# Moving a gating branch and half of a branch product into other stages of a fused two-block network

## The diff under test

The gating branch (VectorE's layer norm, TensorE's transposes and spatial products, ScalarE's copies) moves out of its own stage into the latent units 4, 0, 1 and 2. The loads and products of two gain rows, and the router's loads, move into the latent units too. In the recurrence the decay sums of the next (d, t) are issued ahead of the pair products of the one before, on all three engines. The second branch's product (w_branch_b_2) is cut into its four parts (tile t, half), which stand at four places of TensorE's recurrence; VectorE multiplies each by its gate there, so that the merge holds only the first branch. The weights of the two branches change their order, so that the second's are loaded first.

```diff
-        self.norm_order = ["mix", "mem", "mixed", "cross", "ctx", "ffn", "final", "lat", "rec", "cm", "post", "moe", "post2"]
+        self.norm_order = ["mix", "mem", "mixed", "cross", "ctx", "ffn", "final", "lat", "cm", "rec", "post", "moe", "post2"]
...
-        self.rec_t, self.gate_t = region(16384, GH, SEQ), region(17408, GH, SEQ)
+        self.rec_t = region(16384, GH, SEQ)
+        self.gate_t = self.normed[:, :, GW:2 * GW].rearrange("p a (b t) -> p a b t", b=2)
...
-        for name in ("w_branch_a_2", "w_branch_b_2"):
+        for name in ("w_branch_b_2", "w_branch_a_2"):
...
-    sync_gated_rows(k, sp)
+        if unit == 8:
+            sp.wait_ge(S["x_final"], NT)
+            sync_gated_row(k, sp, "g_post_mix_2")
+        if unit == 10:
+            sp.wait_ge(S["rows_gated"], 1)
+            sync_gated_row(k, sp, "g_post_ffn_2")
+        if unit == 4:
+            sync_router(k, sp)
+    sync_unit(k, sp, ("w_branch_b_2", 0))
     sync_unit(k, sp, ("w_branch_a_2", 0))
-    sync_unit(k, sp, ("w_branch_b_2", 0))
...
-        middle = {5: tensor_weigh_keys, 6: tensor_states}.get(unit)
+        middle = {5: tensor_weigh_keys, 6: tensor_states, 4: tensor_spatial_turn, 1: tensor_spatial,
+                  2: tensor_gate_turn}.get(unit)
         tensor_unit(k, pe, ("lat", unit), k.uses["lat_turn", 3].emptied, (S["left_low"], k.left_at("lat")),
                     (lambda: middle(k, pe)) if middle else None)
     tensor_recurrence(k, pe)
-    tensor_gating(k, pe)
     tensor_merge(k, pe)
...
+    tensor_turn(k, pe, "k0_turn", k.p2[:, 1], GH, (6, 7), [(S["lat_keys_ready"], 2)] * 2)
+    tensor_branch_b(k, pe, 0, 0, 3 - 2 * k.units["lat", 2].slot)
+    tensor_turn(k, pe, "k1_turn", k.p2[:, 2], GH, (6, 7), [(S["lat_keys_ready"], 4)] * 2)
+    tensor_edges(k, pe, 0)
+    tensor_factors(k, pe, 0, 0)
+    tensor_factors(k, pe, 0, 1)
+    tensor_branch_b(k, pe, 0, 1, LOCAL_LEVELS - 1)
+    tensor_pairs(k, pe, 0, 0)
+    tensor_edges(k, pe, 1)
+    tensor_factors(k, pe, 1, 0)
+    tensor_pairs(k, pe, 0, 1)
+    tensor_across(k, pe, 0)
+    tensor_factors(k, pe, 1, 1)
+    tensor_pairs(k, pe, 1, 0)
+    tensor_across(k, pe, 1)
+    tensor_branch_b(k, pe, 1, 0, LOCAL_LEVELS - 1)
+    tensor_pairs(k, pe, 1, 1)
...
+    tensor_branch_b(k, pe, 1, 1, 3)
     tensor_turn(k, pe, "rec_turn", k.normed, GH, (4, 5), [(S["rec_gated"], t + 1) for t in range(NT)])
...
+def tensor_branch_b(k, pe, t, half, b):
+    tensor_branch(k, pe, "w_branch_b_2", t, half, lambda x: k.gate_t[:, x // 2, x % 2, :], k.uses["gate_turn", 1].emptied, b)
...
+def tensor_branch(k, pe, name, t, half, left, ready, b):
+
+    unit, u = k.units[name, 0], k.use((name, t, half), b)
+    pe.wait_ge(k.emptied[b], u.n - 1)
+    pe.wait_ge(k.S[f"weights{unit.slot}_landed"], unit.landed)
+    pe.wait_ge(*ready)
+    for x in range(4):
+        mm = pe.e.matmul(k.bank[b][:, :], left(x)[:, t * P:(t + 1) * P],
+                         wide(k.slots[unit.slot])[:, x, half * UNIT:(half + 1) * UNIT], start=(x == 0), stop=(x == 3))
+    mm.then_inc(pe.up(k.filled[b]), 1)
+    unit.done = pe.last
...
+            tensor_branch(k, pe, "w_branch_a_2", t, half, lambda x: k.rec_t[:, x, :], k.uses["rec_turn", 1].emptied,
+                          2 * t + half)
...
+            scalar_spatial_loads(k, act)
+        if unit == 4:
+            scalar_spatial(k, act)
...
+        if d:
+            scalar_gate_turned(k, act)
...
+    scalar_edges(k, act, 0)
+    scalar_factors(k, act, 0, 0)
+    scalar_factors(k, act, 0, 1)
+    scalar_edges(k, act, 1)
+    scalar_factors(k, act, 1, 0)
+    scalar_across(k, act, 0)
+    scalar_factors(k, act, 1, 1)
+    scalar_across(k, act, 1)
...
+        if unit in (8, 10):
+            vector_gated_row(k, dve, (8, 10).index(unit))
+        if unit == 4:
+            vector_spatial_centered(k, dve)
+        if unit == 0:
+            vector_spatial_normed(k, dve)
...
+        if d == 0:
+            vector_spatial(k, dve)
...
+    vector_branch_b(k, dve, 0, 0)
+    vector_edges(k, dve, 0)
+    vector_factors(k, dve, 0, 0)
+    vector_branch_b(k, dve, 0, 1)
+    vector_factors(k, dve, 0, 1)
+    vector_pairs(k, dve, 0, 0)
+    vector_edges(k, dve, 1)
+    vector_factors(k, dve, 1, 0)
+    vector_pairs(k, dve, 0, 1)
+    vector_factors(k, dve, 1, 1)
+    vector_pairs(k, dve, 1, 0)
+    vector_branch_b(k, dve, 1, 0)
+    vector_pairs(k, dve, 1, 1)
+    vector_branch_b(k, dve, 1, 1)
...
+def vector_branch_b(k, dve, t, half):
+
+    u, g = k.uses["w_branch_b_2", t, half], k.p2[:, 9 + half, t, :]
+    dve.wait_ge(*u.filled)
+    dve.wait_ge(*k.uses[("lat", 9 + half), t].emptied)
+    dve.e.tensor_tensor(g, k.bank[u.b][:, :], g, ALU.mult).then_inc(dve.empties(u), 1)
...
+            dve.e.tensor_tensor(dst, k.bank[u.b][:, :], k.p2[:, 7 + half, t, :], ALU.mult).then_inc(dve.empties(u), 1)
+            dve.own()
+            dve.e.tensor_tensor(dst, dst, k.p2[:, 9 + half, t, :], ALU.add).then_inc(dve.up(S["merged_ready"]), 1)
```

More of the change, by code:

```diff
@@ L610, in sync_bias, with sync_gated_row, sync_router @@
         sp.e.dma_start(k.bias[:, :, dst_off:dst_off + width], view).then_inc(S["bias_spread"].sem, 16)
-def sync_gated_rows(k, sp):
+def sync_gated_row(k, sp, name):
+    sp.e.dma_start(k.row_g[:, :], k.a[name][0].partition_broadcast(P)).then_inc(k.S["row_g_landed"].sem, 16)
+def sync_router(k, sp):
     a, S = k.a, k.S
[L615 to L620, removed]
     sp.wait_ge(*k.uses["states", 1].filled)
@@ L987, in tensor_recurrence @@
     tensor_turn(k, pe, "q_turn", k.p2[:, 0], GH, (4, 5), q_ready)
[L988 to L1026, removed]
@@ L1040, in tensor_recurrence, with tensor_edges @@
         mm.then_inc(pe.up(k.filled[u.b]), 1)
+    tensor_branch_b(k, pe, 1, 1, 3)
     tensor_turn(k, pe, "rec_turn", k.normed, GH, (4, 5), [(S["rec_gated"], t + 1) for t in range(NT)])
-def tensor_gating(k, pe):
-    S = k.S
+def tensor_edges(k, pe, d):
+    near, far = d, 1 - d
+    first, second = DECAY_SIDES[d]
+    for h in range(GH):
+        u = k.use(("edge", d, h), 4 + h)
+        o, hs = k.bank[u.b], slice(h * P, (h + 1) * P)
+        pe.wait_ge(k.emptied[u.b], u.n - 1)
+        pe.wait_ge(k.S["lat_decay_ready"], 1)
+        pe.e.matmul(o[:, 0:2 * P], k.lf[:, d, near, hs], k.masks[:, first:second + 1, :].rearrange("p m t -> p (m t)"),
+                    start=True, stop=True)
+        pe.e.matmul(o[:, 2 * P:3 * P], k.lf[:, d, far, hs], k.masks[:, second, :], start=True, stop=True)
+        pe.e.matmul(o[:, 3 * P:4 * P], k.lf[:, d, far, hs], k.masks[:, second, :], start=True, stop=False)
+        pe.e.matmul(o[:, 3 * P:4 * P], k.lf[:, d, near, hs], k.masks[:, MASK_ALL, :], start=False, stop=True).then_inc(
+            pe.up(k.filled[u.b]), 1)
@@ new lines, in tensor_factors, with tensor_pairs @@
+def tensor_factors(k, pe, d, t):
+    for h in range(GH):
+        u = k.use(("factors", d, t, h), 4 + h)
+        pe.wait_ge(k.emptied[u.b], u.n - 1)
+        pe.e.matmul(k.bank[u.b][:, :], k.lf[:, d, t, h * P:(h + 1) * P],
+                    k.masks[:, LOCAL_LEVELS * d:LOCAL_LEVELS * (d + 1), :].rearrange("p l t -> p (l t)"),
+                    start=True, stop=True).then_inc(pe.up(k.filled[u.b]), 1)
+def tensor_pairs(k, pe, d, t):
+    pe.wait_ge(k.S["factors_ready"], NT * d + t + 1)
+    for level in range(LOCAL_LEVELS):
+        u = k.use(("pairs", d, t, level), level)
+        pe.wait_ge(k.emptied[u.b], u.n - 1)
+        for h in range(GH):
+            keys = k.key0[:, t, h, :] if level == 0 else k.factors[:, t, h, level, :]
+            mm = pe.e.matmul(k.bank[u.b][:, h * P:(h + 1) * P], keys, k.factors[:, t, h, level, :], start=True, stop=True)
+        mm.then_inc(pe.up(k.filled[u.b]), 1)
@@ new lines, in tensor_across @@
+def tensor_across(k, pe, d):
+    u = k.use(("across", d), 4 + d)
+    pe.wait_ge(k.emptied[u.b], u.n - 1)
+    pe.wait_ge(k.S["edges_ready"], d + 1)
+    for h in range(GH):
+        mm = pe.e.matmul(k.bank[u.b][:, h * P:(h + 1) * P], k.edge[d][:, h, 0, :], k.edge[d][:, h, 2, :], start=True, stop=True)
+    mm.then_inc(pe.up(k.filled[u.b]), 1)
+def tensor_branch_b(k, pe, t, half, b):
+    tensor_branch(k, pe, "w_branch_b_2", t, half, lambda x: k.gate_t[:, x // 2, x % 2, :], k.uses["gate_turn", 1].emptied, b)
@@ L1046, in tensor_gating, with tensor_spatial_turn @@
+def tensor_spatial_turn(k, pe):
     u = k.use("ws_turn", 6)
     pe.wait_ge(k.emptied[6], u.n - 1)
-    pe.wait_ge(S["spatial_landed"], 16)
+    pe.wait_ge(k.S["spatial_landed"], 16)
     for g in range(4):
@@ L1051, in tensor_gating, with tensor_spatial @@
     mm.then_inc(pe.up(k.filled[6]), 1)
-    pe.wait_ge(*u.emptied)
+def tensor_spatial(k, pe):
+    pe.wait_ge(*k.uses["ws_turn"].emptied)
     for t in range(NT):
-        u = k.use(("spatial", t), 2 + t)
+        u = k.use(("spatial", t), 4 + t)
         pe.wait_ge(k.emptied[u.b], u.n - 1)
-        pe.wait_ge(S["cm_normed"], t + 1)
+        pe.wait_ge(k.S["cm_normed"], t + 1)
         for g in range(4):
```

(221 more changed lines are left out.)

## The program it belongs to

```python
p_lat = h_lat @ w_in                 # 5632 columns: 11 units of 512
ql, fl_fwd, fl_bwd, il, gl, cml, gtl = jnp.split(p_lat, SPLIT_IDX, axis=-1)
...                                  # o: gated recurrence of q, k = 1 - f, v in both directions
a  = (rms_norm_2(o, g_out) * jax.nn.silu(g)).reshape(B, n_tok, HG_WIDTH)
u, v = jnp.split(jax.nn.gelu(cm), 2, axis=-1)
v  = layer_norm(v, ln_g, ln_b)
z  = jnp.einsum('gpq,bnqgc->bnpgc', w_s, v) + b_s
bm = u * z
ga, gb = jnp.split(gt, 2, axis=-1)
y  = jax.nn.sigmoid(ga) * (a @ w_a) + jax.nn.sigmoid(gb) * (bm @ w_b)
return y @ w_o
```

## The kernel as it stood

| | before |
|---|---|
| median of 3 runs | 1511.27 us (1509.72 to 1512.3) |
| the profiled execution | 1513.28 us, span 1511.6 us, mean granted TensorE clock 0.956 |
| busy: TensorE, VectorE, ScalarE | 90%, 32%, 28% of the span |
| latent units end, recurrence begins | about 743 us |
| gating begins, branch products begin | 832.7 us, 849.7 us |
| w_out begins, w_out ends | 881.8 us, about 909 us |

### Its profile

The page is one execution under the profiler, slowest core; times in us unless marked ns, Lnnn a source line. Parts: engine busy times, 40 slices in busy tenths (PEclk is TensorE's granted clock), DMA queues, the critical chain, the costliest instruction groups (busy, mean ns, idle before and its releaser), DMA issues. The chain is left out here.

```text
span 1511.6 us, 19038 instructions
## 1 busy us (share of the span) xinstructions
PE 1365.9 (90%) x7557; PEld 827.7 (55%) x7558; DVE 481.9 (32%) x806; ACT 425.5 (28%) x733; POOL 30.0 (2%) x60
## 2 busy tenths in 40 slices
PE   6999988899999998999876796899999999999996
PEld 3666666675666665677655344554444444444442
DVE  3323534264232436332444315211212211212212
ACT  4234432433432425343531012111111211111211
POOL 1000000010000001000000001000000000000000
PEclk9999998999999999999997797899999999999998
DMA  8852324157785545344320174089999999999991
GB/s 319 268 206 89 112 86 153 68 180 264 267 282 165 201 168 193 115 164 167 106 102 20 43 305 184 1 326 362 396 391 396 395 391 367 395 392 396 397 386 40
DMA packets 112395, 349.81 MB, mean 231 GB/s; under 512 B 5294, under 2 KB 32420, under 8 KB 104017
## 3 DMA queue, kind: packets, MB, share of 16 engines
q1 hardware_dynamic: 109928, 343.91, 59.9%
q10 hardware_dynamic: 2408, 5.11, 1.0%
HBM read 347.93 MB, written 1.07 MB: 231 GB/s over the span
## 5 line engine op out<-in xcount | busy, mean ns | idle before, releaser
L766 PE MATMUL bank<-weights,act_t 128*128 128x512 f32 x336 | 155.9, 611 | 18.2 <-DVE act_t L1870 9.3
L766 PEld LDWEIGHTS bank<-weights,act_t 128*128 128x128 f32 x336 | 64.8, 196 | 88.8 <-issue 87.1
L1223 PE MATMUL bank<-weights,mem_t 128*32 128x512 f32 (+1 forms) x992 | 113.2, 594 | 0.0
L1223 PE MATMUL bank<-work,mem_t 128*32 128x512 f32 (+1 forms) x992 | 113.2, 594 | 0.0
L2368 DVE TENSOR_TENSOR result_low<-bank,result 128x512 fp32r<-128x512 f32 x64 | 44.3, 692 | 132.3 <-ACT result L1742 132.3
L2362 DVE SCALAR_TENSOR_TENSOR work<-work,small,bank 128x256 f32<-128x256 f32 x32 | 15.4, 481 | 213.0 <-ACT work L1719 213.0
L1908 DVE TENSOR_TENSOR weights_low<-weights,ffn_split_weights_high 128x1024 fp32r<-128x1024 f32 x58 | 68.2, 1221 | 39.7 <-ACT ffn_split_weights_high L1470 39.5
L1470 ACT ACTIVATE ffn_split_weights_high<-weights 128x1024 fp32r<-128x1024 f32 x58 | 58.0, 1049 | 52.6 <-DMA weights<-in_w_down 28.3
L1742 ACT ACTIVATE result<-bank 128x512 fp32r<-128x512 f32 x64 | 38.2, 597 | 109.7 <-PE bank L1238 109.7
L1223 PEld LDWEIGHTS bank<-weights,mem_t 128*32 128x32 f32 (+1 forms) x992 | 31.9, 111 | 67.1 <-issue 66.8
L1223 PEld LDWEIGHTS bank<-work,mem_t 128*32 128x32 f32 (+1 forms) x992 | 31.8, 111 | 67.2 <-issue 66.9
(11 more groups left out here) (389 smaller groups left out, 2364.9 us busy)
## 6 DMA issues: line engine op xcount, KB each, us to landing
work<-in_w_expert_gu SPq DMA_DIRECT2D x32, 2048.0 KB, 12.0
weights<-in_w_expert_gu SPq DMA_DIRECT2D x32, 2048.0 KB, 10.9
weights<-in_w_in SPq DMA_DIRECT2D x20, 2048.0 KB, 7.9
work<-in_w_expert_down SPq DMA_DIRECT2D x32, 1024.0 KB, 9.7
side_slot<-in_w_expert_down SPq DMA_DIRECT2D x32, 1024.0 KB, 7.3
side_slot<-in_w_ada SPq DMA_DIRECT2D x12, 2048.0 KB, 8.4
weights<-in_w_gate SPq DMA_DIRECT2D x11, 1024.0 KB, 5.3
weights<-in_w_up SPq DMA_DIRECT2D x11, 1024.0 KB, 7.9
```

What stands on the lines that cost most here:

```text
L766: mm = pe.e.matmul(k.bank[b][:, :], u.left[:, u.r0 + r, t * P:(t + 1) * P], k.slots[u.slot][:, r, :], start=u.start and r == 0, stop=u.sto ...
L1223: mm = e.matmul(k.bank[b][lo:hi, :], k.gathered[s][:, x, lo:hi], k.gu[s][:, own * k.KD + x, :], start=(x == 0), stop=(x == k.KD - 1))
```

## On the chip

The kernel now needs 2.5% less time.

The changed kernel takes 1474.56 us (median of 4 runs, 1472.86 to 1476.09) against 1511.78 us (4 runs, 1509.72 to 1513.71): ratio of new to old 0.9754, 95% interval 0.9736 to 0.9772, 37 us less. The forecast was 1475 us. Its profiled execution took 1472.86 us, with a span of 1471.1 us and a mean granted clock of 0.971 (before 0.956).

What follows compares the result with a forecast made beforehand. Between latent units and w_out, a chain passing between TensorE, ScalarE and VectorE was taken to bound the kernel. 18.1 + 13.8 + 7 + 4 + 8 - 9 - 5 = about 37 us less: 1475 us, range 1466 to 1487 us.

Steps and rivals of the forecast that it cites:

- The gating stage: Stage from 831.55 to 849.69 us, mostly waiting for the layer norm: moving it into the latent units saves 18.1 us.
- 5 us in the latent units: TensorE's work from the moved gating stage, estimated at full clock, adds 5 us to the latent units.
- Half of the branch products out of the merge: Merge: half of the 27.66 us of branch products leaves it, 13.8 us.
- The recurrence: TensorE's waits there, 21.2 us, take in the 13.8 us of moved products and leave some 7 us.
- 21.2 us of waits: Recurrence: TensorE waits 16.8 us in four waits for VectorE's factors and 4.4 us for the turned keys.
- 4 us behind it: Behind the recurrence: the turns of its rows wait 1.0 and 2.9 us, filled by the second branch's last part.
- 8 us from the clock: Recurrence stretch: its clock of 0.78 should rise with denser work, counted as 8 us.
- 9 us of new waits: Third part waits for bank 3; last part holds VectorE before it scales the recurrence's rows; together a 9 us cost.
- The new wait: Recurrence: the second branch's third part needs bank 3, which VectorE empties late; counted within 9 us of new waits.
- The strongest way to the other side: In-order queues delay the latent units' weight splitting by 18 us; bank waits lengthen the recurrence by 13.8 us or more: 1516 us.

## Review

### Why the prediction was right

The forecast was 1475 us, 37 us less, and 1474.56 us was measured, 37 us less. The mechanism is the forecast one, shown part by part. The main cause: between the latent units and w_out TensorE stood idle for 40.1 us of 138.5, and ran 98.3 us of products at a mean granted clock of 0.83; the change takes away 26.4 us of the idle time and 12.2 us of the busy time, at the price of 2.5 us in the latent units. Of the 12.2 us, 6.9 are the gating's products, which now stand in the latent units; the other 5.3 us are the same products at a higher clock.

- **The gating stage.** It was forecast to give 18.1 us and to cost 5 us in the latent units. With this part alone the kernel went from 1510.21 to 1495.82 us, 14.5 us by the ratio (11.5 us in its own trace: 18.1 less 2.5 in the latent units, 1.9 in slower branch products, 0.9 of a new wait ahead of them and 1.3 in the recurrence). The cost in the latent units was 2.5 us, half of the forecast: the stage's products, 6.9 us at a clock of 0.50, take 3.6 us at full clock, and 1 us of that falls into a wait that the last latent unit had before.
- **Half of the branch products out of the merge.** Forecast 13.8 us, measured 11.3 us (27.66 to 16.38). What was mis-sized is the half that stays: the forecast let it keep its speed. Before, the branch products ran at a granted clock of 1.00 from their start, right behind the gating's last products, which ran at 0.50. Now they stand right behind the turn of the recurrence's rows, and the first 4 us of them, 821.88 to 826 us, run at 0.50 (windows view of the branch products, before and after):

```profile
849.69:877.35 27.66, 27.66 (x65) 12.00 (x64) 6.92 (x10) 0.60 (x1) 0.00 (x0) 1.00 0.22 76
```

```profile
821.88:838.30 16.42, 16.37 (x32) 6.90 (x32) 4.16 (x7) 0.00 (x0) 0.00 (x0) 0.85 0.10 36
```

It is the gating's move that brings this, not that of the second branch: with the gating alone moved, the first branch's products took 15.85 us, and the second's behind them, as many, 13.90 us.

- **The recurrence.** Forecast: 21.2 us of waits filled by 13.8 us of moved products (7 us left over), 4 us behind it, 8 us from the clock, 9 us of new waits; net 10. Measured: from the turn of the queries to the end of the turn of the recurrence's rows 88.2 us before and 78.1 us after, net 10.1. The net idle time fell from 26.4 to 10.3 us, 16.1 less, where 21.2 + 4 - 9 = 16.2 was forecast, but that is a sum of errors that cancel: the 21.2 us of waits fell by 20.2, the waits behind the recurrence only by 1.1 us (3.9 to 2.8) in place of 4, and the new waits took 5.2 us (4.15 for bank 3, 1.1 more ahead of the last products) in place of 9. Two more terms were off and cancel: the moved products took 17.2 us in place of 13.8, as one of the four parts ran at a lowered clock (6.43 us, the others 3.60), and the rest of the recurrence gained some 11 us from the clock in place of 8, of which the pair products alone give 22.9 - 14.9 = 8 us.
- **The clock as a cause of its own.** That waits lower it was argued in the forecast from one stretch at 0.78. It is shown by useless products put into the four waits of 4.2 us of the kernel before: the kernel's own products kept their dependencies and got ready no earlier, all four groups of pair products went from 5.2 to 6.1 us down to 3.84 us, and the kernel from 1510.85 to 1502.02 us. The Trainium skill's page "TensorE: Matmul & The Clock Gate", section "HAM oscillation — how this bites in real kernels", tells of a kernel that waits for DMA between bursts of products and starts each burst at the lower clock. This case's traces agree, for waits on VectorE: behind waits of 4.2 us the pair products took 5.2 to 6.1 us, with the waits filled 3.84 us.
- **The new wait.** The forecast saw that the third of the second branch's four parts would wait for PSUM bank 3 behind VectorE's copies. It waited 4.15 us and then ran 2.8 us longer at a lowered clock. With that part moved ahead of the pair products before it the stretch from the recurrence to w_out was 6.2 us shorter, and the kernel took 1469.32 us (ratio 0.9724 against 0.9754).
- **What the forecast left open:** whether the decay sums one block ahead (the lookahead) and the moved branch parts add up. Beyond the gating, the lookahead alone gives 14.5 us, the branch parts alone 17.1 us, both together 22.7 us, 9 us less than the sum. By these medians about half of it is the wait for bank 3 and what hangs on it: with the one part moved ahead, both together give 27.2 us, 4.4 us less than the sum. The rest fits the waits ahead of the first and the last pair products, which both can fill; only the branch parts, which need nothing of the recurrence, reach the wait for the turned keys (4.4 to 0.9 us), and only the lookahead reaches the two middle waits.

Added up as the traces show it, the change gave 18.1 (gating) + 11.3 (merge) + 10.1 (recurrence) - 0.9 (a wait that now stands ahead of the branch products) - 2.5 (latent units) = 36.1 us. That the forecast met the time within 1 us is in part luck: the merge gave 2.5 us less than forecast and the latent units cost 2.5 us less, and in the recurrence the errors cancel as told above.

The strongest way to the other side, latent units held up by 18 us and parts of the branch that wait for banks, came true only in the small: the latent units took 142 us in all five kernels that have the gating there, and one part of four waited.

What stays open: each ratio carries an interval of about 2.5 us to either side, so the shares of the three parts are known no better than that. The traces, one for each kernel, give 11.5 us for the gating, and beyond it 18.3 us for the lookahead, 17.7 for the branch parts and 24.6 for both (31.0 with the one part moved ahead): the same order of things, with other sizes.

### What to carry to other kernels

Where a stretch passes a chain back and forth between engines, put into each wait of TensorE some work that does not hang on that chain: here it gained the wait, and the clock of the products behind it. Before summing several such moves, list which waits each can reach; two that fill the same wait are not worth their sum (14.5 and 17.1 us gave 27.2 at best). And place a moved product by the bank that it writes: where the bank's last reader is still to finish, it brings a wait of its own (4.15 us here, and 2.8 us of clock; with it the two moves gave only 22.7 us). The Trainium skill's "Perfetto Trace Analysis", section "Optimization Strategy", says of regimes with different limits that "performance may be improved by interleaving those regimes"; the latent units, full on TensorE, took the gating's 18.1 us for 2.5 us.

### What the runs showed of the hardware

Useless work made a kernel faster: 16 products of 128x512 (four in each of four waits, which the profile counts as eight) cut 8.8 us. The four groups of pair products behind them took 22.9 us without and 15.4 us with them, and the granted clock over the 60 us that hold the four groups was 0.83 without and 1.00 with them (windows view, first of the kernel before, then with the useless products):

```profile
757.00:817.00 60.00, 42.53 (x205) 33.08 (x205) 31.53 (x59) 15.83 (x38) 0.00 (x0) 0.83 0.14 56
```

```profile
757.00:817.00 60.00, 53.02 (x298) 37.71 (x297) 31.30 (x59) 15.72 (x46) 2.41 (x4) 1.00 0.05 18
```
